# A transposed tile crosses partition quadrants through an HBM scratch instead of by sixteen SBUF transfers

### What is the reference?

```python
def swiglu(h, w_gate, w_up, w_down):
    return (jax.nn.silu(h @ w_gate) * (h @ w_up)) @ w_down
...
x = x + 0.5 * swiglu(rmsnorm(x, norm_ffn1[l]), w1_gate[l], w1_up[l], w1_down[l])
...
x = x + 0.5 * swiglu(rmsnorm(x, norm_ffn2[l]), w2_gate[l], w2_up[l], w2_down[l])
```

### Which lines change?

Four stores write the squares to a scratch in HBM, one for each partition quadrant; two loads bring them back, each over all 128 partitions; between them SyncE waits until the stores have landed. In the fast strips the squares are formed behind piece 11 instead of 13, and the sums T1 and T3 are formed behind the splits of pieces 0 and 1 instead of ahead of them.

```diff
-MERGE_AT, PRODUCT_AT, SQUARE_H_AT, SPLIT_FAST_AT = 2, 4, 13, 18
+MERGE_AT, PRODUCT_AT, SQUARE_H_AT, SPLIT_FAST_AT = 2, 4, 11, 18
...
-EXCHANGE_AT, EXCHANGED = 6, 16 * 16
+EXCHANGE_AT, EXCHANGED = 6, 16 * 2
...
+        h_squares = nc.dram_tensor("h_squares", (SB, SQ, SB, 2, P), F32, kind="Internal").ap()
...
                 sp.wait_ge(h_squared, n + 1)
                 for q in range(SB):
-                    for c in range(SB):
-                        for_half = dst[c * SQ:(c + 1) * SQ, :, :, :].rearrange(
-                            "p (t q) k j -> p t q (k j)", q=SB)[:, :, q, :]
-                        sp.dma_start(for_half, squared[q * SQ:(q + 1) * SQ, c, :, :]
-                                     .rearrange("p (t k) j -> p t (k j)", k=SB)).then_inc(h_turned, 16)
+                    sp.dma_start(h_squares[:, :, q, :, :].rearrange("c i t m -> i c (t m)"),
+                                 squared[q * SQ:(q + 1) * SQ, :, :, :]
+                                 .rearrange("p c m j -> p c (m j)")).then_inc(h_stored, 16)
+                sp.wait_ge(h_stored, SB * 16 * (n + 1))
+                for t in range(2):
+                    sp.dma_start(dst[:, t * SB:(t + 1) * SB, :, :].rearrange("p q k j -> p q (k j)"),
+                                 h_squares[:, :, :, t, :].rearrange("c i q m -> (c i) q m"))\
+                      .then_inc(h_turned, 16)
...
                 turn, first, fi = f["turn"] + 2 * i, fast_first(f, i), f["sb"] + i
                 nth = f["fast"] + i - 1
-                add_sum(nth, T1, turn, shift)
-                add_sum(nth, T3, turn, shift)
                 for p in range(FAST_PIECES):
                     split_fast(first, p, shift)
+                    if p == B11_1:
+                        add_sum(nth, T1, turn, shift)
+                        add_sum(nth, T3, turn, shift)
```

More of the change, by code:

```diff
@@ L258, in layer_kernel @@
         h_squared = sem("h_squared")
+        h_stored = sem("h_stored")
         summed = sem("summed")
```

### Where does the old version spend its time?

How to read it: one execution, slowest core, us unless ns; L and a number is a source line. 1 busy time by engine, 2 the same in 40 slices (tenths; PEclk the granted TensorE clock), 3 DMA queues, 4 the chain that set the end, 5 groups by cost and what they waited for, 6 DMA issues and landing times.

```text
span 1749.1 us, 20856 instructions
## 1 busy us (share of the span) xinstructions
PE 1716.8 (98%) x7638; PEld 1414.0 (81%) x7638; DVE 1231.0 (70%) x1417; ACT 844.4 (48%) x989; POOL 19.6 (1%) x24
## 2 busy tenths in 40 slices
PE   9999999999999999999999999999999999999998
PEld 8777777778888888888888888777777788888886
DVE  6977878786555566587977888778787865554554
ACT  6555555554443444454554555555555544444443
POOL 0000000000000000000040000000000000000000
PEclk9999999999999999999999999999999999999999
DMA  8465656567656555666544554555556676665552
GB/s 288 156 204 203 204 203 204 203 204 240 220 197 203 193 193 192 199 216 193 169 148 165 193 192 155 204 203 204 203 204 203 204 251 211 206 217 193 192 193 96
DMA packets 203121, 346.27 MB, mean 198 GB/s; under 512 B 11768, under 2 KB 46512, under 8 KB 202928
## 3 DMA queue, kind: packets, MB, share of 16 engines
q1 hardware_dynamic: 201120, 344.06, 58.7%
q10 hardware_dynamic: 1936, 1.32, 0.2%
HBM read 331.71 MB, written 2.10 MB: 191 GB/s over the span
## 4 chain that ended last, share of the span: by engine, by line
PE 76%; SPq 9%; DMA 8%; DVE 3%; issue 2%; ACT 2%; ACTq 0%; DVEq 0%
PE banks L523 22%; PE banks L524 22%; PE banks L525 22%; SPq L388 8%; DMA raw<-in_w_gate 8%; PE banks L627 2%; PE banks L626 2%; PE banks L625 2%; ACT w_hi L1006 2%; PE banks L509 2%; PE banks L542 2%; DVE w_lo L1427 1%; DVE squared L1280 1%; PE banks L512 1%; SPq L405 1%
## 5 line engine op out<-in xcount | busy, mean ns | idle before, releaser
L1196 DVE TENSOR_TENSOR w_lo<-raw,w_hi 128x1024 fp32r<-128x1024 f32 x366 | 449.5, 1231 | 348.1 <-ACT w_hi L867 346.4
L867 ACT ACTIVATE w_hi<-raw 128x1024 fp32r<-128x1024 f32 x366 | 386.7, 1060 | 511.0 <-PE banks L525 484.9
L523 PE MATMUL banks<-w_hi,act 128*128 128x512 f32 x1280 | 500.9, 391 | 7.5 <-DVE w_lo L1427 7.4
L524 PE MATMUL banks<-w_hi,act 128*128 128x512 f32 x1280 | 498.2, 389 | 0.0
L525 PE MATMUL banks<-w_lo,act 128*128 128x512 f32 x1280 | 498.1, 389 | 0.0
L1427 DVE TENSOR_TENSOR w_lo<-raw,w_hi 128x1024 fp32r<-128x1024 f32 (+1 forms) x288 | 330.5, 1162 | 111.7 <-ACT w_hi L1006 108.8
L1006 ACT ACTIVATE w_hi<-raw 128x1024 fp32r<-128x1024 f32 (+1 forms) x288 | 284.5, 1009 | 242.8 <-PE banks L525 153.7
L523 PE MATMUL banks<-w_hi,h 128*128 128x512 f32 x832 | 323.8, 389 | 0.0
L525 PE MATMUL banks<-w_lo,h 128*128 128x512 f32 x832 | 323.7, 389 | 0.0
L524 PE MATMUL banks<-w_hi,h 128*128 128x512 f32 x832 | 323.7, 389 | 0.0
L523 PEld LDWEIGHTS banks<-w_hi,act 128*128 128x128 f32 x1280 | 240.2, 188 | 64.4 <-DVE w_lo L1427 15.1
(11 more groups left out here) (171 smaller groups left out, 1105.2 us busy)
## 6 DMA issues: line engine op xcount, KB each, us to landing
raw<-in_w_down SPq DMA_DIRECT2D x88, 1024.0 KB, 5.0
raw<-in_w_gate SPq DMA_DIRECT2D x84, 1024.0 KB, 5.5
raw<-in_w_up SPq DMA_DIRECT2D x84, 1024.0 KB, 5.3
raw<-in_w_in SPq DMA_DIRECT2D x32, 1024.0 KB, 5.2
raw<-in_w_out SPq DMA_DIRECT2D x16, 1024.0 KB, 5.0
turned<-squared SPq DMA_DIRECT2D x320, 32.0 KB, 1.9
raw<-in_w_up SPq DMA_DIRECT2D x8, 512.0 KB, 10.0
raw<-in_w_gate SPq DMA_DIRECT2D x7, 512.0 KB, 10.5
```

The lines of the kernel that those rows point to most:

```text
L523: pe.matmul(dst, operand[:, k, hi], w_hi[:, s, w], start=k == first, stop=False)
L524: pe.matmul(dst, operand[:, k, lo], w_hi[:, s, w], start=False, stop=False)
L867: act_e.activation(w_hi[:, s, :], raw[:, (p // 2) % RAW_SLOTS, off:off + PIECE], ACT.Copy).then_inc(hi_ready, 1)
L1196: dve.tensor_tensor(w_lo[:, s, :], raw[:, (p // 2) % RAW_SLOTS, off:off + PIECE], w_hi[:, s, :].bitcast(F32), ALU.subtract).then_inc(lo_re ...
```

### What were the times without the change?

| | before |
|---|---|
| median of 3 runs | 1750.34 us |
| profiled execution / its span | 1750.84 us / 1749.1 us |
| TensorE busy | 1716.8 us (98%), granted clock 0.998 |
| VectorE busy | 1231.0 us (70%) |
| ScalarE busy | 844.4 us (48%) |
| one split on VectorE in a fast strip (L1427) | 1162 ns |
| wait of ScalarE for the exchange (L932) | 97.8 us in 16 waits |

### Did it help?

Run time went down by 1.3%.

The changed kernel took 1726.47 us (median of 4 runs, 1726.12 to 1729.08), the kernel before in the same comparison 1750.39 us (4 runs). The ratio is 0.9866, 95% interval 0.9849 to 0.9883: faster by 1.3%, 24 us. The profiled execution's span is 1725.0 us.

The account below looks back on a forecast made before the run. TensorE was taken to bound the kernel; 23.1 us of idle plus 6 us of restarts gave up to 29 us, less about 3 us for VectorE: 26 us, so 1724 us, with 1716 to 1738 in 8 of 10 cases.

Parts of the forecast that it names:

- What bounds the kernel, and where it stalls: Whole kernel: TensorE bounds it, busy 1716.8 of 1749.1 us, idling above all between fast strips because of the exchange.
- up to 29: Fast-strip boundaries: recoverable time, 23.1 us of idle plus 31 restarts at an estimated 0.2 us each, 6 us.
- the sixteen waits on an ordinary piece: TensorE ahead of piece 18: 7.4 us in 16 waits, behind ScalarE waiting up to 6.8 us for the turned squares.
- the sums held up pieces 0 and 1: Next strip's start: T1 and T3 wait 23.3 us for the up chunk, ahead of the splits; TensorE waits 15.7 us.
- Issuing: six issues in 4 us, plus a landing of 2 to 5 us: SyncE's queue at the exchange: this replaces sixteen issues holding it 11.03 us, and begins about 2.5 us earlier.
- 5 to 7 were foreseen: Next strip's first chunk: issued 5 to 7 us earlier; squares back near 129 us instead of 135.
- Nothing is added: VectorE and TensorE: the change was said to give them no additional work.
- The sum: 26 us less, 1724 us: Whole kernel: nearly all of up to 29 us comes back, less a rest of about 3 us.
- The 3 us left over for a VectorE: Around pieces 2 to 12: VectorE, denser there now, holds TensorE for about 3 us of the gain.
- The way to the other side: Strip boundaries: late stores and SyncE's wait delay the first piece 1 us in 16 strips, 1766 us; slower: 0.03.

### Why was the prediction right, and where it was not?

The main cause of the measured outcome: before, the next fast strip's weight chunks were issued behind the sixteen transfers on SyncE's queue, and the third of them ended last ahead of TensorE's piece 2. The change gets the first chunk issued earlier in the strip, by 3.8 us in the median of the 14 boundaries of two fast strips (4.4 us at the one read in detail), and 23.2 of the 24.1 us by which the span fell are gaps between matmuls (37.0 us before, 13.8 after). Holding the queue for 4.6 us more (median) in the changed kernel, with tiny transfers and nothing else, took it from 1726.5 to 1772.5 us. In all eight kernels measured TensorE's stall at a boundary is what the third chunk's rounding comes later than about 15 us behind that of piece 17: 17.1 us and a stall of 2.1 us before, 15.35 and 0.35 after, 13.7 and none with the squares alone moved.

- **What bounds the kernel, and where it stalls.** The prediction named TensorE, at the boundary of two fast strips, behind the exchange. That is right. The stalls on `w_lo` in the fast strips of the kernel before add up to 28.2 us in 31 gaps, against "up to 29".
- **That the sixteen waits on an ordinary piece stood ahead of piece 18, because ScalarE waited for the squares.** Wrong. The trace has 14 of the 16 ahead of piece 2, behind the third chunk, and 2 ahead of piece 18. The outcome survived, by luck as far as this step goes, because the chunks and the squares hung on the same issues.
- **That the sums held up pieces 0 and 1, so that moving them frees TensorE.** Wrong as a cost. With the sums alone moved the kernel took 1749.3 us against 1747.7, and the wait only went from piece 0 to piece 2 (25.4 us there). Put back into the changed kernel they left it at 1726.0 us. They stood in the shadow of the third chunk: with the way through HBM alone they waited even longer for their chunk (30.1 us against 23.3), and the kernel was faster by 1.4%.
- **Issuing: six issues in 4 us, plus a landing of 2 to 5 us.** The issues were sized about rightly (3.4 us). The landing was not: a store took 6.9 us (median), and the queue stood 5.9 us for it in each exchange, because the stores directly follow two 1 MB chunks. With the squares formed at their old place the first store is issued 3.8 us behind the last of these chunks instead of 0.7, and a store landed in 3.6 us. The Trainium skill, page "DMA: Bandwidth & Descriptors", section "Queues, rings and completion order", says that each DMA engine takes its descriptors in ring order; the traces fit that, with 6.9 us directly behind the chunks and 3.6 us behind a pause. From the exchange's first issue to the next strip's first chunk it took 10.5 us instead of 11.75, and the first chunk came 4.4 us earlier where 5 to 7 were foreseen; the squares came 3.0 us earlier, not 6. (The medians over the 14 boundaries are 3.8 and 2.0 us.)
- **"Nothing is added".** For TensorE and VectorE this holds (VectorE 1231.0 us busy before, 1229.1 after). For the DMA engines it does not: the page has 357.8 MB moved, not 346.3, the third chunk took 12.0 us from issue to rounding instead of 9.3, and a gate chunk 7.2 us to land instead of 5.5. That is most of what is left of the stall: TensorE's waits for `w_lo` in the fast strips, with their restarts, come to 7.5 us after the change, and to 2.0 us with the sixteen transfers put back into it.
- **The sum: 26 us less, 1724 us.** Measured 1726.5. The 3 us left over for a VectorE that was thought to hold TensorE came out as 7.5 us behind the third chunk instead. The size is right, in part by luck: the place of the second wait, the cost of the sums and the landing of the stores were not, and any step that brings the third chunk forward by 2 us gives back nearly the whole stall.
- **The way to the other side**, stores queued behind two chunks and SyncE's wait holding the queue longer than sixteen issues, was real in its first half: the stores landed late (6.9 us). It was the two pieces of head start that put them there, so the start 3.2 us earlier was lost again: with the way through HBM alone the first chunk was issued 1.9 us behind the rounding of piece 17, in the whole change 2.4 us.

How the parts add up: squares formed two pieces earlier, alone, 1719.2 us (ratio 0.9835); the way through HBM alone 1722.9 (0.9859); the sums alone 1749.3 (1.001); the first and the last together without HBM 1720.9 (0.9831); the first two together 1726.0 (0.986); all three 1726.5 (0.9866). Either of the first two removes nearly the whole stall, so they do not add, and where the squares come early the HBM way is a loss of about 5 us. The sixteen transfers, too, land late when they begin early (the median rises from 1.9 to 3.3 us), but nothing on the queue waits for them. That the cost of the HBM way is the reading back ahead of the chunks rests on the traces (the third chunk took 9.3 us, the median over the 14 boundaries, where the extra transfers gave the reading back time to finish, and 11.8 otherwise); a kernel with the scratch and the loads issued behind the chunks was not tried.

### What carries over to other kernels?

Where one engine's queue issues both an exchange and the next stage's loads, look in the chain of waits for the load that ends last, and price the exchange by how long it keeps that load from being issued. Before replacing a transfer scheme, try to start it earlier: here one constant brought 1.65%, and the cheaper-looking scheme 1.4% or less. A wait for stores in the middle of a queue pays for what was issued just ahead of them (6.9 us to landing here against 3.6), so an earlier start can be eaten up by a longer landing; and bytes read back just ahead of a load delay that load. A wait that one line names (15.7 us ahead of piece 0) can move to the next piece unchanged, so ask what else arrives at the same time.

### What did the runs show of the hardware?

- Issuing took longer than moving: in the kernel before, sixteen transfers of 32 KB held SyncE's queue for 11.03 us, with 0.64 us between starts (median over the whole kernel), while each landed in 1.9 us. The Trainium skill, page "DMA: Bandwidth & Descriptors", section "Issuing engines are not separate DMA queues", calls the time to initiate a DMA "usually small relative to the DMA itself"; here it was a third of it, and sixteen in a row were nearly six times as long. A whole 1 MB load took 0.37 to 0.41 us to issue.
- The Trainium skill, page "DMA: Bandwidth & Descriptors", section "Rules for kernel authors", advises to coalesce many small transfers. With the squares formed late that held here, although the coalesced ones go through HBM and need a wait on the queue (1722.9 against 1747.7 us). Once they began early, sixteen transfers of 32 KB were the faster way (1720.9 against 1726.5 us); the measurement decides.
- In the kernel with the queue held, TensorE stood for 4.7 us at a boundary and came back at half clock. Windows (columns: window, us, busy time and instructions of PE, PEld, DVE, ACT, POOL, granted clock, DMA share, GB/s), and TensorE's own rows behind them:

```profile
148.00:152.00 4.00, 0.68 (x3) 0.21 (x2) 2.44 (x3) 1.17 (x2) 0.00 (x0) 1.00 1.05 386
152.00:157.00 5.00, 3.80 (x11) 3.06 (x12) 5.00 (x5) 2.73 (x3) 0.00 (x0) 0.66 0.12 43
```

```profile
153.20 0.79 PE L535 MATMUL banks<-w_hi,act 128*128 128x512 f32 x1 [4.52 <-DVE w_lo L1439]
153.79 0.63 PE L536 MATMUL banks<-w_hi,act 128*128 128x512 f32 x1
154.22 0.63 PE L537 MATMUL banks<-w_lo,act 128*128 128x512 f32 x1
```

The granted clock was 1.00 (2.4 GHz) until 152 us and 0.66 on average over the next 5 us, with starts 0.43 us apart where 0.23 is usual, which is the 1.2 GHz level. Its page has TensorE busy for 1722.8 us with the same 7638 matmuls, 13.6 us more than in the changed kernel, so the extra stalls cost more than their idle time. In the kernel before, with stalls of at most 1.8 us in the fast strips, no run of matmul starts 0.43 us apart follows a stall at a boundary of two fast strips.
